# Moving a projection ahead of the latent ones, and the latent attention's rotary and sums of squares into the rounds of the differential attention

**Trace summary.** How to read it: one execution, slowest core, us unless ns; L and a number is a source line. 1 busy time by engine, 2 the same in 40 slices (tenths; PEclk the granted TensorE clock), 3 DMA queues, 4 the chain that set the end, 5 groups by cost and what they waited for, 6 DMA issues and landing times. The chain is left out here.

```text
span 2860.8 us, 37753 instructions
## 1 busy us (share of the span) xinstructions
PE 2643.7 (92%) x13720; PEld 2133.6 (75%) x13724; DVE 1098.7 (38%) x1878; ACT 755.2 (26%) x1533; POOL 1883.9 (66%) x1562
## 2 busy tenths in 40 slices
PE   6999789999999997999889999999998998979987
PEld 5788567877888886788667778888887875677755
DVE  4453655111210113344565201210111497526783
ACT  3332474100120202342374100120111214212251
POOL 4647504888898995747522888898896772366704
PEclk9999999999999998999999999999998998999989
DMA  4322101333233232322200233223234320142202
GB/s 121 104 56 79 41 9 38 89 95 93 92 96 96 94 98 75 114 66 69 61 8 23 81 96 96 89 93 99 96 96 88 88 78 27 38 86 76 81 1 74
DMA packets 159284, 214.74 MB, mean 75 GB/s; under 512 B 51696, under 2 KB 69360, under 8 KB 159088
## 3 DMA queue, kind: packets, MB, share of 16 engines
q1 hardware_dynamic: 120336, 207.27, 24.6%
q10 hardware_dynamic: 38752, 4.95, 1.4%
HBM read 210.06 MB, written 2.10 MB: 74 GB/s over the span
## 5 line engine op out<-in xcount | busy, mean ns | idle before, releaser
L293 POOL TENSOR_TENSOR weight_parts<-weight_ring,zero 128x512 fp32r<-128x512 f32 (+3 forms) x736 | 799.8, 1087 | 749.2 <-PE ps L376 356.8
L296 POOL TENSOR_TENSOR weight_parts<-weight_ring,weight_parts 128x512 fp32r<-128x512 f32 (+3 forms) x804 | 1066.9, 1327 | 129.1 <-ACT weight_parts L304 70.9
L378 PE MATMUL ps<-h_feature_major_high,weight_parts 128*128 128x512 f32 x2304 | 589.2, 395 | 17.7 <-POOL weight_parts L293 11.6
L378 PEld LDWEIGHTS ps<-h_feature_major_high,weight_parts 128*128 128x128 f32 x2304 | 431.0, 189 | 124.4 <-POOL weight_parts L293 19.3
L376 PE MATMUL ps<-weight_parts,h_feature_major_high 128*128 128x512 f32 (+3 forms) x1920 | 436.8, 366 | 19.7 <-POOL weight_parts L293 8.5
L376 PEld LDWEIGHTS ps<-weight_parts,h_feature_major_high 128*128 128x128 f32 x1920 | 338.3, 190 | 73.9 <-POOL weight_parts L293 10.0
L378 PE MATMUL ps<-h_feature_major_low,weight_parts 128*128 128x512 f32 x1152 | 311.4, 392 | 0.0
L376 PE MATMUL ps<-weight_parts,ut_high 128*128 128x512 f32 x1024 | 254.7, 390 | 0.0
L378 PEld LDWEIGHTS ps<-h_feature_major_low,weight_parts 128*128 128x128 f32 x1152 | 218.5, 190 | 46.5
L524 PE MATMUL ps<-arena 64*128 64x512 f32 (+9 forms) x704 | 174.7, 498 | 65.3 <-ACT probs L641 47.0
L376 PE MATMUL ps<-weight_parts,h_feature_major_low 128*128 128x512 f32 (+3 forms) x960 | 230.1, 362 | 0.0
(11 more groups left out here) (264 smaller groups left out, 2881.0 us busy)
## 6 DMA issues: line engine op xcount, KB each, us to landing
weight_ring<-in_w_in SPq DMA_DIRECT2D x272, 256.0 KB, 2.6
weight_ring<-in_w_mlp SPq DMA_DIRECT2D x256, 256.0 KB, 2.7
weight_ring<-in_w_out SPq DMA_DIRECT2D x64, 256.0 KB, 2.6
weight_ring<-in_w_mem_kv SPq DMA_DIRECT2D x32, 256.0 KB, 2.7
weight_ring<-in_w_diff_o SPq DMA_DIRECT2D x32, 256.0 KB, 2.7
weight_ring<-in_w_in SPq DMA_DIRECT2D x32, 170.0 KB, 2.7
weight_ring<-in_w_in SPq DMA_DIRECT2D x32, 168.0 KB, 2.2
weight_ring<-in_w_in SPq DMA_DIRECT2D x32, 163.0 KB, 2.2
```

The costliest lines, as they stand in the source:

```text
L293: self.nc.gpsimd.tensor_tensor(high, raw, self.m["zero"][:].broadcast_to([P, raw.shape[1]]), ALU.add).then_inc(self.s["slab_high"], 1)
L296: self.nc.gpsimd.tensor_tensor(low, raw, high.bitcast(F32), ALU.subtract).then_inc(self.s["slab_split"], 1)
L378: last = self.nc.tensor.matmul(banks[:, t, :], w[:, cut], h, **ends)
```

**Starting point.**

| what | value |
|---|---|
| median, lowest, highest of 3 runs | 2864.3, 2863.35, 2870.47 us |
| profiled execution: its own time, its span | 2863.35, 2860.8 us |
| granted TensorE clock, mean | 0.966 |
| PE busy | 2643.7 us (92%) |
| PEld busy | 2133.6 us (75%) |
| POOL busy | 1883.9 us (66%) |
| DVE busy | 1098.7 us (38%) |
| ACT busy | 755.2 us (26%) |

**Task.**

```python
def first_block(x, mem, positions, ...):        # for each of DEPTH = 2 layers; SEQ 512, D_MODEL 1024
    h = rmsnorm(x, g_mix)
    p = h @ w_in                                 # q, k of diff (1024 each), v of diff 1024, latent 672, cross q 512, gates 3072
    o_diff = diff_attention(...)                 # 8 heads, two softmax maps each, o0 - lam * o1
    o_mla = latent_attention(...)                # 8 heads of 96: 64 plain, 32 with rotary
    o_cross = memory_cross_attention(...)        # 4 heads over 256 memory rows
    x = x + gated_mix(o_diff @ w_diff_o, o_mla @ w_mla_o, o_cross @ w_cross_o) @ w_out
    x = x + relu(rmsnorm(x, g_mlp) @ w_mlp1) ** 2 @ w_mlp2

def latent_attention(c_q, c_kv_kr, qa_gain, w_qb, kva_gain, w_kvb, q_gain, k_gain, cos, sin):
    q = (rmsnorm(c_q, qa_gain) @ w_qb).reshape(B, S, 8, 96)
    q_nope, q_rope = jnp.split(q, [64], axis=-1)
    q_rope = rotary(q_rope, cos, sin)
    c_kv, k_rope = jnp.split(c_kv_kr, [256], axis=-1)
    kv = (rmsnorm(c_kv, kva_gain) @ w_kvb).reshape(B, S, 8, 128)
    k_nope, v = jnp.split(kv, [64], axis=-1)
    k_rope = rotary(k_rope, cos, sin)            # one for all 8 heads
    q = rmsnorm(concat(q_nope, q_rope), q_gain)  # sums of squares over 96, per row and head
    k = rmsnorm(concat(k_nope, k_rope), k_gain)
    return causal_block_attention(q, k, v, 96 ** -0.5)
```

**Patch.** In the first block, three things. The join's small product (line 604) is a scalar_tensor_tensor in place of a tensor_scalar with two operands from memory. The group dv1 goes from behind kvb1 to between dv0 and qb0, and the four turns of the differential q and k go from inside lat1 to inside dv1 (three) and qb0 (one). VectorE's preparation of the latent q and k is cut by row tile (rotary, sums of squares of q, of k; 12 pieces in place of a full rotary and four double-tile squares), and all of it lies between rounds 9 and 28 of the attention, where two double-tile pieces lay before.

```diff
--- before.py
+++ after.py
@@ -601,7 +601,7 @@
             first, second = (self.m["probs"][:, u % 3, j, 0:a["n"]] for j in range(2))
             v.reciprocal(r, sums)
             v.drain()
-            v.tensor_scalar(r[:, 1:2], r[:, 1:2], sums[:, 0:1], a["joined"], ALU.mult, ALU.mult)
+            v.scalar_tensor_tensor(r[:, 1:2], r[:, 1:2], a["joined"], sums[:, 0:1], ALU.mult, ALU.mult)
             v.drain()
             v.scalar_tensor_tensor(first, second, r[:, 1:2], first, ALU.mult, ALU.add).then_inc(self.s["scaled"], 1)
             return
@@ -701,13 +701,12 @@
         "mk": tok(io["w_mem_kv"], 0, W512, tiles=2), "mv": tok(io["w_mem_kv"], W512, W512, tiles=2),
         "dq0": tok(w_in, 0, W512, by="dve"), "xq_t": dict(turned, inside="dq1"), "mk_t": dict(turned, inside="dq1"),
         "dq1": tok(w_in, W512, W512, by="dve"), "dk0": tok(w_in, 2 * W512, W512, by="dve"), "dk1": tok(w_in, 3 * W512, W512),
-        "lat0": tok(w_in, C_LAT, LATW // 2),
-        "d_t0": dict(turned, inside="lat1"), "d_t1": dict(turned, inside="lat1"), "d_t2": dict(turned, inside="lat1"),
-        "d_t3": dict(turned, inside="lat1"), "lat1": tok(w_in, C_LAT + LATW // 2, LATW // 2),
+        "lat0": tok(w_in, C_LAT, LATW // 2), "lat1": tok(w_in, C_LAT + LATW // 2, LATW // 2),
         "lat_t0": dict(parts, inside="dv0"), "lat_t1": dict(parts, inside="dv0"), "dv0": tok(w_in, C_DV, W512),
+        "d_t0": dict(turned, inside="dv1"), "d_t1": dict(turned, inside="dv1"), "d_t2": dict(turned, inside="dv1"),
+        "dv1": tok(w_in, C_DV + W512, W512), "d_t3": dict(turned, inside="qb0"),
         "qb0": tok(io["w_mla_qb"], 0, W512, QLORA // P), "qb1": tok(io["w_mla_qb"], W512, MH * MQK - W512, QLORA // P),
         "kvb0": tok(io["w_mla_kvb"], 0, W512, KVLORA // P, at=3), "kvb1": tok(io["w_mla_kvb"], W512, W512, KVLORA // P, at=3),
-        "dv1": tok(w_in, C_DV + W512, W512),
         "m_t0": turned, "m_t1": turned, "m_t2": turned, "m_t3": turned,
     }
 
@@ -813,7 +812,7 @@
     A = Attention(nc, m, s, units)
     assert U3 == len(units)
 
-    prep_rounds = [U1 + 2 + 2 * k for k in range(4)]
+    prep_rounds = [U1 + 1 + 3 * k // 2 for k in range(3 * TT + 2)]
 
     one = lambda name: io[name][bass.ds(layer, 1)]
     small = [
@@ -901,12 +900,13 @@
             L.project(pe, "dq1", ht, {4: turn_xq, 6: turn_mk})
             L.project(pe, "dk0", ht)
             L.attend(pe, A, 0, U1, ("dk1", ht), ("lat0", ht))
-            L.project(pe, "lat1", ht, {1 + 2 * k: lambda k=k: turn_diff(k) for k in range(4)})
-            L.project(pe, "dv0", ht, {2: lambda: turn_latent(0), 4: lambda: turn_latent(1)})
+            L.project(pe, "lat1", ht)
+            L.project(pe, "dv0", ht, {2: lambda: turn_latent(0), 5: lambda: turn_latent(1)})
+            L.project(pe, "dv1", ht, {2 + 2 * k: lambda k=k: turn_diff(k) for k in range(3)})
             L.emptied(pe, "lat_t1")
-            for name in ("qb0", "qb1", "kvb0", "kvb1"):
+            L.project(pe, "qb0", latt, {1: lambda: turn_diff(3)})
+            for name in ("qb1", "kvb0", "kvb1"):
                 L.project(pe, name, latt)
-            L.project(pe, "dv1", ht)
             L.attend(pe, A, U1, U2)
             pe.wait_ge(s["mla_roped"], 2 * TT)
             for k in range(2):
@@ -1042,8 +1042,6 @@
             A.steps(0, U1, (3, A.copy), (0, A.exp), ahead=2)
             roots(st_d[:, :, 24:32])
             empty("lat0", latq[:, :, 0:LATW // 2], width=LATW // 2)
-            for k in range(4):
-                empty(f"d_t{k}", qkt[:, 4 * k:4 * k + 4, :])
             full(act, "lat1")
             rest = QLORA - LATW // 2
             a.activation(latq[:, :, LATW // 2:], L.banks("lat1")[:, :, 0:rest], ACT.Copy)
@@ -1052,6 +1050,10 @@
             L.write_high("lat_t1", split["lat_t1"])
             empty("dv0", dv[:, :, 0:W512])
             roots(st_lat)
+            for k in range(3):
+                empty(f"d_t{k}", qkt[:, 4 * k:4 * k + 4, :])
+            empty("dv1", dv[:, :, W512:])
+            empty("d_t3", qkt[:, 12:16, :])
             qflat = view(arena, 0, TT, MH * MQK)
             act.wait_ge(s["latent_normed"], 1)
             for k, (at, width) in enumerate(((0, W512), (W512, MH * MQK - W512))):
@@ -1066,7 +1068,6 @@
                     a.activation(km[:, t, 4 * k:4 * k + 4, 0:MNOPE], bank[:, :, 0:MNOPE], ACT.Copy, scale=st_lat[:, t, 1:2])
                     last = a.activation(vm[:, t, 4 * k:4 * k + 4, :], bank[:, :, MNOPE:], ACT.Copy, scale=st_lat[:, t, 1:2])
                 last.then_inc(emptied, 1)
-            empty("dv1", dv[:, :, W512:])
             def round_out(u):
                 act.wait_ge(s["weighted"], u + 1)
                 h, i = units[u]["pair"], units[u]["i"]
@@ -1278,14 +1279,13 @@
 
 
             qr = [qm[:, :, :, MNOPE + 16 * k:MNOPE + 16 * (k + 1)] for k in range(2)]
-            turning = view(scratch, 0, 2, TT, MH, 16)
-            squared_of = view(m["probs"][:].rearrange("p a b n -> p (a b n)"), 1536, 2, MH, MQK), view(outs, 4096, 2, MH, MQK)
+            turning, squared = view(scratch, 0, 2, MH, 16), view(scratch, 256, MH, MQK)
             both = ((qm, st_qm), (km, st_km))
 
-            def rotate_mla():
+            def rotate_mla(t):
                 a_, b_ = turning[:, 0], turning[:, 1]
-                x1, x2 = qr
-                cb, sb_ = (bc(z, [P, TT, MH, 16], 2) for z in (rc, rs))
+                x1, x2 = (z[:, t] for z in qr)
+                cb, sb_ = (bc(z[:, t, :], [P, MH, 16], 1) for z in (rc, rs))
                 v.tensor_tensor(a_, x2, sb_, ALU.mult)
                 v.tensor_tensor(b_, x1, sb_, ALU.mult)
                 v.drain()
@@ -1294,14 +1294,14 @@
                 v.drain()
                 v.tensor_tensor(x1, x1, a_, ALU.subtract)
                 v.tensor_tensor(x2, x2, b_, ALU.add)
-                v.tensor_copy(km[:, :, :, MNOPE:], bc(krope, [P, TT, MH, MROPE], 2))
+                v.tensor_copy(km[:, t, :, MNOPE:], bc(krope[:, t, :], [P, MH, MROPE], 1))
                 v.drain()
 
             def square_mla(t, which):
-                (src, st), squared = both[which], squared_of[which]
-                v.tensor_tensor(squared, src[:, t:t + 2], src[:, t:t + 2], ALU.mult)
-                v.drain()
-                v.tensor_reduce(st[:, t:t + 2, :], squared, AX.X, ALU.add)
+                src, st = both[which]
+                v.tensor_tensor(squared, src[:, t], src[:, t], ALU.mult)
+                v.drain()
+                v.tensor_reduce(st[:, t, :], squared, AX.X, ALU.add)
                 v.drain()
 
             def mean_mla():
@@ -1315,13 +1315,10 @@
                 v.tensor_scalar(st_qm, st_qm, MQK ** -0.5, None, ALU.mult)
                 v.drain().then_inc(s["mla_scales"], 1)
 
-            pieces = [lambda t=t: square_mla(t, 1) for t in range(0, TT, 2)]
+            pieces = [lambda t=t: rotate_mla(t) for t in range(TT)]
+            pieces += [lambda t=t, w=w: square_mla(t, w) for t in range(TT) for w in range(2)]
             pieces += [mean_mla, rstd_mla]
             assert len(pieces) == len(prep_rounds)
-            L.emptied(dve, "qb1")
-            rotate_mla()
-            for t in range(0, TT, 2):
-                square_mla(t, 0)
             L.emptied(dve, "kvb1")
             A.steps(U1, U2, (0, A.maximum), (1, A.scale), between=dict(zip(prep_rounds, pieces)))
             def round_low(u):
```

**Effect.** Change in run time: +1.1%.

| | before | after |
|---|---|---|
| median of the runs | 2863.82 us (4 runs, 2861.97 to 2870.47) | 2896.98 us (4 runs, 2887.73 to 2899.86) |
| ratio, 95% interval | 1 | 1.0108, 1.0093 to 1.0124 |
| span of the profiled execution | 2860.8 us | 2890.2 us |
| granted TensorE clock, mean | 0.966 | 0.961 |
| VectorE busy in all | 1098.7 us | 1092.7 us |

The kernel is 33.2 us slower. VectorE's busy time over the whole span is even 6 us less, so the loss is not more work but where the work lies.

What follows compares the result with a forecast made beforehand. VectorE was taken to set the attention's pace: 16.1 us a layer added (14.6 for pieces, some 1.5 for a later start) less 7.8 given back, about +8, taken as 7.5, 15 us for both: 2879 us, range 2862 to 2892.

Steps and rivals of the forecast that it cites:

- give-backs: Gains set against the attention's growth: GpSimd's splits, waits under kvb and at the turns, small product, clock; 7.8 us a layer.
- the small product: In the attention's join: each of 32 small products falls by 0.05 us from 0.27 us, perhaps 1.6 us gained.
- the clock: In the attention: short pieces spread out leave TensorE no idle stretch long enough to lose its clock, about 2 us gained.
- ahead of the attention: Under dv1, GpSimd's splits unslowed by VectorE's squares (TensorE waited 2.2 us); under kvb and at the turns, about 2 us more.
- the moved pieces: Between the attention's rounds: all latent preparation exposed in full, 21.6 in place of 7.0 us, +14.6 us a layer.
- a later start: The attention starts some 1.5 us later, waiting for kvb1's eight small evictions and not for dv1's one.
- its rounding of the sum: The sum of about +8 us a layer was taken as 7.5, and 15 us for both layers.
- What bounds the attention: In the differential attention VectorE sets the pace, nearly without a gap, so work put between rounds is exposed in full.
- The size of the pieces: Between the attention's rounds: eight square pieces of about 1.9 us are 15.2 us, four rotary pieces of 1.6 are 6.4 us.
- splits that run free: Under dv1: GpSimd's splits are no longer slowed by VectorE's squares, where TensorE waited 2.2 us.
- turns that no longer wait for the rotary: Ahead of the attention: about 2 us more gained under kvb and at the turns, which no longer wait for the rotary.

**Why the prediction was wrong.**

It said slower, 2879 us, in a range up to 2892; measured were 2897 us. The direction and the main mechanism held, and the sum was 18 us short. What failed are its give-backs: a gain of 1.6 us a layer from the small product, which was a loss of about 2; a gain of 2 from the clock, which did not come; and 4.2 us ahead of the attention, of which 3.3 came on average. It let the attention grow by 12.5 us a layer (14.6 for the moved pieces and 1.5 for a later start, less 1.6 for the small product and 2.0 for the clock); it grew by 17.1, so 9 of the 18 us lie there. Ahead of the attention it gave back 4.2 us a layer; 4.9 and 1.7 came, which is 1.8 us more, and 1.6 are its rounding of the sum. The last 5.6 us lie outside of what it added up: 1.8 in the other code of the profiled execution, 3.8 between that execution and the median.

**What bounds the attention: right.** The prediction read from the trace before that four rounds take 7.66 us without a piece of preparation and 15.4 us with two, and concluded that VectorE sets the pace and that work put between the rounds is exposed in full. With the pieces alone moved between the rounds the kernel took 24.1 us more (ratio 1.0088, interval 1.0071 to 1.0105); VectorE's busy time in each attention rose by 13.6 us and the attention by 13.7 and 13.5. "In full" was somewhat too strong: the undisturbed rounds keep TensorE as busy as VectorE (21.9 and 20.3 of 22.9 us before the change), and of the 16.8 us of VectorE's time that the pieces add, about 3 disappear in waits that were there before. This is the main cause of the outcome: the rotary and the sums of squares of the latent q, which had run at 283 to 302 us under projections where VectorE has nothing else to do, now run where it is the engine that the others wait for. After the change the two attentions grew from 81.2 and 81.3 to 98.3 and 98.3 us, 34.2 us in all, and the kernel by 33.2 (29.4 in the profiled executions, which these stretches are from).

**The size of the pieces: too small, but without harm.** Estimated were 1.6 us for a rotary piece and 1.9 for a square piece, 14.6 us of added work a layer. They take 1.90 and 2.06 us, 24.1 us in place of 7.3, which is 16.8 added. Since 3 of these are absorbed, the 13.6 us by which the attention grew lie even below the 14.6 forecast: two errors cancelled, which is luck, and this term is not what made the sum short. The operations shrink by less than their size: a rotary operation on 128 columns takes 0.29 us and one on 512 columns 0.69, a square on 768 columns 0.95 and on 1536 columns 1.75. With the same work in larger pieces at the same place VectorE was busy 3 us less in each attention, the attentions were 1.4 and 2.8 us shorter, and the kernel took 2887.1 us.

**The small product: the wrong sign.** The prediction credited the new form of the join's small product (a scalar_tensor_tensor for a tensor_scalar) with 1.6 us a layer. It does fall from 0.27 to 0.22 us, but where GpSimd runs beside it, it takes 0.33 to 1.53 us, which the tensor_scalar never did (0.27 us in all 64 places, beside GpSimd too). Alone on the kernel before it lengthened the attentions by 3.0 and 2.7 us and the kernel by 8.4 (ratio 1.003, interval 1.002 to 1.0041); the nine rounds beside GpSimd took 24.52 us in place of 21.28, and the rounds before and behind them no longer than before. With GpSimd's scaling cut to one column in 96, one long product was left in each layer where there were five. The Trainium skill, page "SBUF — State Buffer", section "Who interferes with whom", says that a VectorE instruction with two SBUF inputs contends with a GpSimd instruction that reads SBUF, and calls the port pair that the two engines share an exclusive lock. By that rule, which these rows agree with (up to 1.53 us beside GpSimd instructions of 1.5 us), the new form, whose two tensor operands both lie in SBUF, has to wait for the port, and the old one, with one tensor and two per-row scalars, does not. In the kernel with the whole change, putting the old form back shortened the attentions by 2.4 and 1.3 us: VectorE is 2.8 us faster beside GpSimd and 0.8 slower ahead of it, so the term is a loss of about 2 us a layer and not a gain of 1.6. The kernel's time did not move beyond its spread (1.0111, interval 1.0083 to 1.0139, against 1.0108).

**The clock: no gain, and it fell.** The prediction gave back about 2 us a layer because short pieces would leave TensorE no idle stretch long enough to lose its clock; it named no row for that size. After the change the granted clock in the two attentions was 0.84 and 0.88, where it had been 0.96 and 0.92. TensorE's waits for the exponentials in the first attention (total, times, longest) became shorter at the longest, but more in number and in sum, before and after:

```profile
PE ps L524 <- ACT probs L641: 15.0, 13, 4.6
...
PE ps L524 <- ACT probs L641: 20.8, 19, 3.2
```

Timeline of PE after the change, scores of 512 columns, at the full and at the lower clock:

```profile
338.72 1.13 PE L524 MATMUL ps<-arena 64*128 64x512 f32 x4 [0.90 <-ACT probs L641]
...
346.51 0.92 PE L524 MATMUL ps<-arena 64*128 64x384 f32 x4 [3.20 <-ACT probs L641]
...
352.04 2.08 PE L524 MATMUL ps<-arena 64*128 64x512 f32 x4 [2.30 <-ACT probs L641]
```

The four matmuls take 1.13 us at 2.4 GHz and 2.08 at 1.2, soon after TensorE had sat idle for 3.20 us. How much of the time that costs isn't shown; the 17.1 us of each attention are nearly reached without it (13.6 for the pieces, 1.15 for the later start, 2 for the product). In one place it was hidden: with the new product alone the first scores ran at the lower clock and head 1 began 8.31 us after the first score, not 7.36, yet VectorE began its tenth round after 29.0 us in both kernels.

**What comes back ahead of the attention: half right.** Predicted were some 4 us a layer from splits that run free and turns that no longer wait for the rotary of the differential k. The stretch from lat1 to the first score became 4.9 us shorter in the first layer and 1.7 in the second. TensorE's waits for splits under dv1 (2.2 us) are gone; but where it had waited 1.3 us for the rotary, it now waits 1.9 us for a split, as it comes to that slab earlier. The later start was foreseen: the wait between the first and the second score, now for kvb1's eight evictions, is 2.48 us where it was 1.33, 1.15 more against a forecast of 1.5.

**The order of the groups: no gain of its own.** With only the pieces moved and the old order kept, the stretch ahead of the attention took 99.1 us in both layers; with the new order as well it took 99.3 and 100.8, and 100.8 in both layers in the kernel with the old product. So what came back there is due to moving VectorE's work off the projections, not to the order. With the old product in both, adding the new order to the moved pieces also lengthened the attentions by 1.1 and 2.1 us, and the kernel took 2896.0 us in place of 2887.4. Alone on the kernel before, the order costs 10.2 us (ratio 1.0033, interval 1.0021 to 1.0046) by another way: the preparation of q, still ahead of the rounds, then ends at 321 us while the first score is ready at 314. In the whole change that price is not paid, since the preparation has moved as well; the three parts alone sum to 42.7 us, the whole to 33.2.

What stays open: the medians don't say how the 9.6 us between the pieces alone (2887.4 us) and the whole change (2897.0) divide between order and product. The traces put about 4 us of it on the product in the two attentions and most of the rest on the order, but stretches with the same code differ between the executions by up to 6 us (1373.0 to 1379.5 us from the end of the second attention to the end of the kernel), which is as much as is to be divided.

**What to carry to other kernels.**

VectorE at 38% busy over the kernel was at its limit in the attention; before moving work "into idle time" look at the stage's own rows, and leave it under a stage that doesn't need the engine, even if a projection has to be placed so as to cover it. Work cut into pieces for an engine that sets the pace costs its fixed parts each time: read the short form's duration, don't scale the long one's. And an instruction that is 0.05 us faster in isolation can be slower in the kernel, if its new operands put it in another engine's way.

**What the runs showed of the hardware.**

A scalar_tensor_tensor of one column took 0.22 us alone and up to 1.53 us beside GpSimd's 128x768 tensor_tensor (each about 1.5 us), while a tensor_scalar of the same column with two per-row operands took 0.27 us in every one of 64 places. The join's large scalar_tensor_tensor of 128x128, 0.35 us alone, took 1.3 us beside the same multiplication in the kernel before too, while the maxima (tensor_reduce from PSUM, 1.2 us for 128x1024) and the reciprocals (0.15 us) were no longer beside it than elsewhere. That a single column of float32 can wait for a whole GpSimd instruction was not expected.
